# Softmax of the second block in five separately released pieces, with a third exponentials tile

## The chip, the core and the metric

One core of a Trainium2 chip runs the whole program. The metric is the device time of one execution in microseconds (us); a run's figure is the median of several executions. The engines are TensorE (PE: matmuls and transposes; its weight loads are listed as PEld), VectorE (DVE), ScalarE (ACT), GpSimd (POOL) and SyncE (SP, which issues the DMAs). Each engine works through its own list of instructions in order and waits on semaphores that the others raise.

## The reference, cut to what matters

The program is a first block of four layers (pooling, neighbourhood attention, convolution, pooling) and a second block of two layers, in fp32. The change touches the attention of the second block:

```python
def attend(q, k, v):
    s = jnp.einsum('bqkgd,btkd->bkgqt', q, k).astype(jnp.float32) * (HEAD_DIM ** -0.5)
    p = jax.nn.softmax(s, axis=-1).astype(v.dtype)
    return jnp.einsum('bkgqt,btkd->bqkgd', p, v)
```

There are 8 query heads of 64 columns, in pairs (4 pairs of 2 halves), 512 latent queries and 256 context tokens. The latent queries read all 768 keys. In the first of the two layers the 256 context queries are computed as well, and read the 256 context keys.

## The kernel before

`plan()` writes the whole program as one list of steps; each engine's part of `build_blocks` walks through that list and emits what the step means for it. So the order of the calls in `plan()` is the order of the work on every engine. Matmuls are made of three passes (high by high, low by high, high by low halves of fp32 values rounded to fp32r), so nearly every tile that TensorE reads has a rounded copy, made on ScalarE (`..._hi`), and a rest, made on VectorE (`..._lo`).

**A softmax item.** One item is one head and 128 queries: 4 x 2 x 4 = 32 items with 6 key tiles (128 x 768 scores), called n = 0 to 31, in each of the two layers. In the first layer 8 more items follow (n = 32 to 39), in which both halves of the context queries are taken together over 2 key tiles. What happens to item n, with the short names that the text uses:

- S(n), TensorE (L1160; L1147 for the last 8): scores into bank n % 2 of `scores`
- max(n), VectorE (L1738): negated maximum of each row
- exp(n), ScalarE (L1405): exponentials into an `EX` tile (`tmp4` for even n, `tmp2` for odd n), with the sums of rows
- inv(n), VectorE (L1758): the reciprocal of the sums
- scale(n), GpSimd (L880): the `EX` tile times the reciprocal
- T(n), TensorE (L1182; L1175 for the last 8): transposes of it into a turn buffer (there are two, `turns`)
- hi(n), ScalarE (L1389): the rounded transposed probabilities, `pt_hi`
- rest(n), VectorE (L1508, output `pt_lo`): their rest
- V, TensorE (L1204): the product with the values for two items at once, 18 matmuls of 256 columns, into the free end of the turn buffer of T
- outhi and outlo, ScalarE (L1414, `h_hi`) and VectorE (L1508, output `h_lo` from `turns`): the two halves of V's result

**The order of the items.** Step n plans S(n + 2), then (for even n from 4 on, and for n from 33 on at every step) V of an item some steps back, then T(n), then the `soft` step that `s_soft(n)` adds, and then outhi and outlo of V. TensorE's order over an even and an odd step is therefore S(m + 2), V, T(m), S(m + 3), T(m + 1). The `soft` step means on ScalarE hi(n), exp(n + 2), and on VectorE max(n + 2), rest(n), inv(n + 2). In what follows m is an even n with values, and a round is the way from T(m) to T(m + 2).

**The waits.** S(n + 2) waits until the whole `soft` step that read its bank before, the one that ends with inv(n), is done (`free_scores`). T(n) waits for scale(n). V and those T that no V precedes wait for the reader of the turn buffer two turns back (`free_turn`), which is outlo where there was a V and the `soft` step otherwise. outhi waits for all that VectorE has been given up to then, that is for inv(m + 2). max waits for all earlier VectorE and ScalarE steps.

```python
    sc[n].after, sc[n].both = [qk], qt == 4
```

Before the items, with the first two score tiles, the program makes `four2`, the second stage of a Fourier transform (L1239 on TensorE), which uses `tmp1` and `tmp3`. After them follows the output projection `xupd`, whose first tiles wait for the last outlo.

## Time and profile before

| | |
|---|---|
| time, 3 executions (us) | median 2754.66, 2753.6 to 2757.64 |
| the profiled execution: its time, its span (us) | 2755.6, 2753.8 |
| busy share of the span | PE 95%, weight loads 80%, DVE 62%, ACT 35%, POOL 6% |
| granted TensorE clock, mean of full speed | 0.974 |
| softmax items of the second block (us from the span's start) | about 1328 to 1465 and 2225 to 2341 |

Busy time of PE is not PE at its peak, since matmuls overlap and their ends are modelled. Idle time before an instruction stands in brackets behind it, with the instruction that released it. Where an engine's row begins before the row ahead of it has ended, the two overlap; the distance of two starts is then what the first costs the second.

### The profile page before, as it was taken

What the parts mean: (1) busy time and instruction counts of PE and PEld (TensorE: products, weight loads), DVE (VectorE), ACT (ScalarE), POOL (GpSimd) and SP (SyncE); (2) the same over time, 40 slices, a digit from 0 to 9 for tenths busy, and PEclk for the clock granted to TensorE, in tenths of its full rate; (3) what the DMA queues carried; (4) which work ended last, traced back from release to release, by engine and by line L of the source; (5) the groups of instructions that cost most, each with busy time, mean ns of one, the idle gap of its engine ahead of it and who ended that gap; (6) DMA issues with size and microseconds to landing.
All of it is one profiled execution on the core that took longest, in us unless ns stands there. A gap on an engine that the chain in (4) does not pass through costs nothing. (4 is left out here: it accounts for less than half of the span.)

```text
span 2753.8 us, 36222 instructions
## 1 busy us (share of the span) xinstructions
PE 2603.7 (95%) x14006; PEld 2199.4 (80%) x14006; DVE 1694.9 (62%) x2672; ACT 954.9 (35%) x1480; POOL 161.8 (6%) x92
## 2 busy tenths in 40 slices
PE   6999899999899989899899899999998989999999
PEld 3888688887778877778787788888887778888887
DVE  4987666666677988854567864444336456544433
ACT  3222444444332233433463322222223345333222
POOL 0000000000000000000461000000000036000000
PEclk9999999999999999999899999999999999999999
DMA  6243344343355624312002343333121110133232
GB/s 233 90 153 130 130 141 138 136 143 116 118 183 193 193 89 153 130 52 99 1 1 92 109 136 121 124 123 127 65 69 60 62 46 1 62 102 98 92 97 95
DMA packets 88539, 296.30 MB, mean 108 GB/s; under 512 B 10288, under 2 KB 13360, under 8 KB 87856
## 3 DMA queue, kind: packets, MB, share of 16 engines
q1 hardware_dynamic: 88368, 293.98, 32.2%
q8 instruction: 112, 1.84, 0.3%
q14 instruction: 59, 0.48, 0.1%
HBM read 291.85 MB, written 2.10 MB: 107 GB/s over the span
## 5 line engine op out<-in xcount | busy, mean ns | idle before, releaser
L932 PE MATMUL turns<-h_hi,w_hi 128*128 128x512 f32 (+1 forms) x2488 | 802.9, 366 | 34.1 <-DVE h_lo L1511 21.9
L932 PE MATMUL turns<-h_hi,w_lo 128*128 128x512 f32 (+1 forms) x2488 | 782.4, 357 | 0.0
L932 PE MATMUL turns<-h_lo,w_hi 128*128 128x512 f32 (+1 forms) x2488 | 780.2, 357 | 0.0
L932 PEld LDWEIGHTS turns<-h_hi,w_hi 128*128 128x128 f32 x2488 | 430.1, 192 | 122.7 <-DVE h_lo L1511 37.0
L1280 ACT ACTIVATE w_hi<-w_raw 128x1024 fp32r<-128x1024 f32 x300 | 316.1, 1054 | 531.0 <-PE turns L932 518.5
L932 PEld LDWEIGHTS turns<-h_lo,w_hi 128*128 128x128 f32 x2488 | 429.4, 192 | 68.2 <-issue 1.0
L932 PEld LDWEIGHTS turns<-h_hi,w_lo 128*128 128x128 f32 x2488 | 428.6, 191 | 68.4
L1508 DVE TENSOR_TENSOR w_lo<-w_raw,w_hi 128x1024 fp32r<-128x1024 f32 x300 | 366.5, 1222 | 93.4 <-ACT w_hi L1280 93.2
L1511 DVE SCALAR_TENSOR_TENSOR x_lat<-turns,modulation,x_lat 128x512 f32<-128x512 f32 (+1 forms) x121 | 86.1, 711 | 293.1 <-PE turns L932 290.2
L932 PE MATMUL turns<-m_hi,w_lo 128*128 128x512 f32 (+1 forms) x768 | 237.1, 358 | 0.0
L932 PE MATMUL turns<-m_hi,w_hi 128*128 128x512 f32 (+1 forms) x768 | 236.5, 357 | 0.0
L932 PE MATMUL turns<-m_lo,w_hi 128*128 128x512 f32 (+1 forms) x768 | 235.9, 356 | 0.0
L1522 DVE CUSTOM_DVE_ANT_0 ada_raw<-ada_raw,cond_rows,ada_bias 128x1024 f32<-128x1024 f32 x176 | 225.4, 1280 | 4.9 <-DMA ada_raw<-in_adapack 4.5
L1508 DVE TENSOR_TENSOR tmp<-tmp 128x768 f32<-128x768 f32 (+7 forms) x96 | 79.9, 832 | 227.7 <-ACT m_hi L1478 226.9
L880 POOL TENSOR_SCALAR tmp<-tmp,softmax_stats 128x768 f32<-128x768 f32 (+1 forms) x80 | 155.9, 1951 | 332.8 <-DVE softmax_stats L1758 332.5
L932 PEld LDWEIGHTS turns<-m_hi,w_hi 128*128 128x128 f32 x768 | 128.3, 188 | 23.4
L932 PEld LDWEIGHTS turns<-m_lo,w_hi 128*128 128x128 f32 x768 | 128.4, 188 | 22.9
L932 PEld LDWEIGHTS turns<-m_hi,w_lo 128*128 128x128 f32 x768 | 128.8, 188 | 22.1
L1477 ACT ACTIVATE tmp<-turns 128x768 f32<-128x768 f32 (+1 forms) x62 | 43.7, 706 | 277.0 <-PE turns L932 275.2
L1522 DVE CUSTOM_DVE_ANT_0 ada_acc<-ada_raw,cond_rows,ada_bias 128x1024 f32<-128x1024 f32 x88 | 112.7, 1280 | 2.5
L873 POOL MEMSET sk_hi<- 64x768 f32 x4 | 2.9, 737 | 1839.5 <-ACT gmlp_v L1467 1839.4
L1357 ACT ACTIVATE h_hi<-tmp,modulation 128x256 fp32r<-128x256 f32 (+1 forms) x128 | 70.9, 572 | 86.1 <-DVE tmp L1511 86.1
(252 smaller groups left out, 3321.5 us busy)
## 6 DMA issues: line engine op xcount, KB each, us to landing
w_raw<-in_wpack SPq DMA_DIRECT2D x300, 512.0 KB, 3.6
ada_raw<-in_adapack SPq DMA_DIRECT2D x176, 512.0 KB, 4.2
bias<-in_bias SPq DMA_DIRECT2D x64, 320.0 KB, 3.1
ada_first_a<-in_adapack SPq DMA_DIRECT2D x12, 512.0 KB, 8.7
x_lat<-in_xT SPq DMA_DIRECT2D x1, 2048.0 KB, 8.7
x_ctx<-in_ctxT SPq DMA_DIRECT2D x2, 1024.0 KB, 8.7
ada_first_b<-in_adapack SPq DMA_DIRECT2D x4, 512.0 KB, 14.8
cond_rows<-in_crow SPq DMA_DIRECT2D x4, 512.0 KB, 10.2
```

What stands on the lines that cost most here:

```text
L873: ins = pool.memset(x[1 - h][r, :].bitcast(F32), 0.0)
L880: ins = pool.tensor_scalar(ex, ex, ST[:, x.eb, 6 + j:7 + j], None, ALU.mult)
L932: ins = pe.matmul(dst[:, lo:lo + sz], w, x[:, lo:lo + sz], start=first and n == 0, stop=last and n == 2)
L1280: act.activation(Wh[:, w % 3, :], RAW[:, w % 2, :], ACT.Copy).then_inc(w_rounded, 1)
L1357: ins = act.activation(Hh[:, s.k, lo:lo + sz], src[:, lo:lo + sz], ACT.Identity, bias=MOD[:, s.sect, c, s.k:s.k + 1], scale=1.0)
L1477: chain(act.activation(T1[:, 0:t], ps[:, 0:t], ACT.Relu))
L1508: return dve.tensor_tensor(dst, x, y, op)
L1511: return dve.scalar_tensor_tensor(out=dst, in0=x, scalar=c, in1=y, op0=op0, op1=op1)
L1522: ins = dve.tensor_tensor_reduce(dump, ADR[:, n % 2, :], CROW[:, c, :], 0.5, ADAB[:, sect, k:k + 1], ALU.mult, ALU.add, MOD[:, sect, c, k: ...
```

## The change

The `soft` step of the second block becomes five kinds of steps: `smax` (max), `sexp` (exp), `sinv` (inv and scale), `shi` (hi) and `srest` (rest), and outhi becomes `pvhi`, a step of its own. Each is released by a semaphore of its own (`maxima_made`, `exponentials_made`, `sums_inverted`, `probabilities_scaled`, `probabilities_rounded`), in place of the counts of finished steps. A third `EX` tile (`tmp1`) is used in turn with the two, and `softmax_stats` has a third set. The first block's softmax keeps its `soft` steps. S(n + 2) now waits for exp(n) alone, exp(n + 2) waits for max(n + 2) and T(n - 1), and rest(n - 1) is made in step n. The diff, cut to its core:

```diff
@@ -498,38 +498,55 @@
 
         def group(n):
             return n // 2 if n < n_full else n - n_full // 2
-        sc, tr, pv_of, soft = {}, {}, {}, {}
-
-        def s_soft(n):
-
-            soft[n] = add("soft", na=False)
-            soft[n].scores, soft[n].trans = sc.get(n + 2), tr.get(n)
-            for x in (soft[n].scores, soft[n].trans):
-                if x is not None:
-                    x.reader = soft[n]
+        sc, tr, pv_of, rests, inverted = {}, {}, {}, {}, set()
+
+        def s_exp(n):
+            if n in sc:
+                add("smax").scores = sc[n]
+                e = add("sexp", first=n < 3)
+                e.scores, e.trans = sc[n], tr.get(n - 3)
+
+        def s_inv(n):
+            if n in sc and n not in inverted:
+                add("sinv").scores = sc[n]
+                inverted.add(n)
+
+        def s_hi(n):
+            add("shi").trans = tr[n]
+
+        def s_rest(n):
+            if n in tr:
+                sc[n].reader = tr[n].reader = rests[n] = add("srest")
+                rests[n].trans = tr[n]
 
         def s_scores(n):
             if n < len(todo):
                 m, half, qt, nk = todo[n]
-                sc[n] = add("scores", na=False, layer=L, pair=m, half=half, qt=qt, st=n % 2, eb=n % 2, nk=nk)
+                sc[n] = add("scores", na=False, layer=L, pair=m, half=half, qt=qt, st=n % 2, eb=n % 3, nk=nk)
                 sc[n].after, sc[n].both = [qk], qt == 4
 
         def s_pv(n):
             mm = add("pvmm", nk=todo[n][3])
             mm.pt = group(n) % 2
-            mm.after = [soft[n + (n < n_full)], vt]
+            mm.after = [rests[n + (n < n_full)], vt]
             return mm
 
         def s_pv_out(n, of):
             m, half, qt, nk = todo[n]
-            pv_of[m] = of.reader = add("pv", na=False, pair=m, tile=m, half=half, q0=qt * P)
+            add("pvhi", na=False, tile=m, half=half, q0=qt * P).of = of
+            if of.kind == "trans":
+                s_hi(of.nth)
+            pv_of[m] = add("pv", na=False, pair=m, tile=m, half=half, q0=qt * P)
             pv_of[m].of = of
+            if of.kind == "pvmm":
+                of.reader = pv_of[m]
 
 
         mix = []
         for m in range(2):
             s_scores(m)
-            s_soft(m - 2)
+            s_exp(m)
+            s_inv(m)
             s = add("four2", m=m, T=T, has_turn=True)
             s.after = ab
             mix.append(s)
@@ -542,13 +559,22 @@
                 values = n - 3 if n == n_full + 1 else n - 2
             if values is not None:
                 s_pv(values).in_turn = True
-            tr[n] = add("trans", na=False, eb=n % 2, col=n % 2 * P if n < n_full else 0, nk=todo[n][3], has_turn=True, qt=todo[n][2])
+            tr[n] = add("trans", na=False, eb=n % 3, col=n % 2 * P if n < n_full else 0, nk=todo[n][3], has_turn=True, qt=todo[n][2])
             tr[n].pt, tr[n].both = group(n) % 2, n >= n_full
             tr[n].in_turn = values is not None
-            tr[n].after = [soft[n - 2]]
-            s_soft(n)
+            tr[n].scores = sc[n]
             if values is not None:
+                s_exp(n + 2)
+                s_inv(n + 1)
+                s_rest(n - 1)
+                tr[n].nth = n
                 s_pv_out(values, tr[n])
+            else:
+                s_rest(n - 1)
+                s_hi(n)
+                s_exp(n + 2)
+                s_inv(n + 1)
+        s_rest(len(todo) - 1)
         for n in (len(todo) - 2, len(todo) - 1) if both else (len(todo) - 4, len(todo) - 2):
             mm = s_pv(n)
             mm.has_turn = True
@@ -696,7 +722,7 @@
-        EX, PADDED = [T4, T2], [U, T3]
+        EX, PADDED = [T4, T2, T1], [U, T3]
...
@@ -872,9 +901,9 @@
-                if s in n_scaled:
+                if s.kind == "sinv":
                     x = s.scores
-                    pool.wait_ge(dve_done, s.d1)
+                    pool.wait_ge(sums_inverted, nth_soft[x])
...
@@ -1133,6 +1162,9 @@
                     if s.na and s.n0:
                         pe.wait_ge(na_scores_read, s.n0)
                         last_scores[0] = s
+                    elif last_scores[s.st] in nth_soft and last_scores[s.st].layer == s.layer:
+                        pe.wait_ge(exp_made, nth_soft[last_scores[s.st]])
+                        last_scores[s.st] = s
                     else:
                         free_scores(s.st, s)
...
@@ -1165,7 +1197,7 @@
                         free_scores(1, s)
                         dst = SP_[:, 1, :]
                     else:
-                        pe.wait_ge(ex_scaled, n_scaled[s.after[0]])
+                        pe.wait_ge(ex_scaled, nth_soft[s.scores])
                         if not s.in_turn:
                             free_turn(s)
                         dst = PS[:, b, :]
@@ -1376,42 +1408,42 @@
+                elif s.kind == "sexp":
+                    x = s.scores
+                    st, ex, nk = ST[:, x.eb, :], EX[x.eb], x.nk * P
+                    if s.trans is not None:
+                        act.wait_ge(turn_mm, s.trans.turn + 1)
+                    act.wait_ge(max_made, nth_soft[x])
+                    for j in range(1 + x.both):
+                        part = slice(j * nk, j * nk + nk)
+                        ins = act.activation(ex[:, part], SP_[:, x.st, part], ACT.Exp, bias=st[:, 2 + j:3 + j], scale=1.0,
+                                             accum_out=st[:, 4 + j:5 + j])
+                    ins.then_inc(exp_made, 1)
+                elif s.kind == "shi":
+                    x = s.trans
+                    act.wait_ge(turn_mm, x.turn + 1)
+                    wide = P * (1 + x.both)
+                    act.activation(PTh[x.pt][:, 0:x.nk, x.col:x.col + wide],
+                                   PS[:, x.turn % 2, 0:x.nk * wide].rearrange("p (n q) -> p n q", q=wide), ACT.Copy).then_inc(pt_rounded, 1)
...
+                elif s.kind == "pvhi":
+                    r = slice(64 * s.half, 64 * s.half + 64)
+                    give(act.activation(Hh[r, s.tile, s.q0:s.q0 + 256], ps[r, TT:TT + 256], ACT.Copy))
@@ -1719,46 +1751,51 @@
+                elif s.kind == "smax":
+                    x = s.scores
+                    nk, w = x.nk * P, 1 + x.both
+                    scores_in(x.st, x)
+                    src = SP_[:, x.st, 0:nk * w].rearrange("p (j k) -> p j k", k=nk) if x.both else SP_[:, x.st, 0:nk]
+                    dve.tensor_reduce(ST[:, x.eb, 2:2 + w], src, AX.X, ALU.max, negate=True).then_inc(max_made, 1)
+                elif s.kind == "sinv":
+                    x = s.scores
+                    w = 1 + x.both
+                    dve.wait_ge(exp_made, nth_soft[x])
+                    dve.reciprocal(ST[:, x.eb, 6:6 + w], ST[:, x.eb, 4:4 + w]).then_inc(sums_inverted, 1)
+                elif s.kind == "srest":
+                    y = s.trans
+                    dve.wait_ge(turn_mm, y.turn + 1)
+                    dve.wait_ge(pt_rounded, nth_pt[y])
+                    wide = P * (1 + y.both)
+                    done(rest(PTl[y.pt][:, 0:y.nk, y.col:y.col + wide],
+                              PS[:, y.turn % 2, 0:y.nk * wide].rearrange("p (n q) -> p n q", q=wide),
+                              PTh[y.pt][:, 0:y.nk, y.col:y.col + wide]))
                 elif s.kind == "soft":
...
@@ -1768,6 +1805,8 @@
                         take()
                         done(rest(blocks(Ol[r, s.tile, :], s.q0), paired(PVT[r, :]), blocks(Oh[r, s.tile, :], s.q0)))
                     else:
+                        if s.of.kind == "trans":
+                            dve.wait_ge(pt_rounded, nth_pt[s.of])
                         take()
                         done(rest(Hl[r, s.tile, q], ps[r, TT:TT + 256], Hh[r, s.tile, q]))
                 elif s.kind == "spgate":
```

What this does to VectorE's list, in the middle of the first layer's items (names as in the list above; L1758 or L1764 is inv, L1738 or L1759 max, and of L1508 or L1540 the rows with pt_lo are rest, those with h_lo outlo). Before: inv(m + 2), outlo(m), max(m + 3), rest(m + 1), inv(m + 3), max(m + 4), rest(m + 2), inv(m + 4).

```order
L1758 RECIPROCAL softmax_stats_82<-softmax_stats_82 128x1 [waits piece_for_dve]
L1508 TENSOR_TENSOR h_lo_55<-turns,h_hi_54 64x256 [waits turn_mm,piece_for_dve,dve_done,act_done]
L1738 TENSOR_REDUCE softmax_stats_82<-scores 128x1 [waits score_mm1,dve_done,act_done]
L1508 TENSOR_TENSOR pt_lo1_112<-turns,pt_hi1_111 128x6x128 [waits piece_for_dve,turn_mm]
L1758 RECIPROCAL softmax_stats_82<-softmax_stats_82 128x1 [waits piece_for_dve]
L1738 TENSOR_REDUCE softmax_stats_82<-scores 128x1 [waits score_mm0,dve_done,act_done]
L1508 TENSOR_TENSOR pt_lo0_93<-turns,pt_hi0_92 128x6x128 [waits piece_for_dve,turn_mm]
```

And in the changed kernel, outlo(m), rest(m), max(m + 3), inv(m + 2), max(m + 4), inv(m + 3), rest(m + 1), outlo(m + 2):

```order
L1540 TENSOR_TENSOR h_lo_55<-turns,h_hi_54 64x256 [waits probabilities_rounded,turn_mm,piece_for_dve,dve_done,act_done]
L1540 TENSOR_TENSOR pt_lo1_112<-turns,pt_hi1_111 128x6x128 [waits turn_mm,probabilities_rounded,dve_done,act_done]
L1759 TENSOR_REDUCE softmax_stats_82<-scores 128x1 [waits score_mm1]
L1764 RECIPROCAL softmax_stats_82<-softmax_stats_82 128x1 [waits exponentials_made]
L1759 TENSOR_REDUCE softmax_stats_82<-scores 128x1 [waits score_mm0]
L1764 RECIPROCAL softmax_stats_82<-softmax_stats_82 128x1 [waits exponentials_made]
L1540 TENSOR_TENSOR pt_lo1_112<-turns,pt_hi1_111 128x6x128 [waits turn_mm,probabilities_rounded,dve_done,act_done]
L1540 TENSOR_TENSOR h_lo_55<-turns,h_hi_54 64x256 [waits probabilities_rounded,turn_mm,piece_for_dve,dve_done,act_done]
```

rest(m) stood ahead of inv(m + 2) and behind max(m + 2); now outlo(m) is ahead of it, and max(m + 3) stands between it and inv(m + 2).

ScalarE's list (L1389 or L1426 is hi, L1405 or L1419 exp, L1414 or L1446 outhi). Before, from hi(m + 1) on: hi(m + 1), exp(m + 3), hi(m + 2), exp(m + 4), outhi(m + 2).

```order
L1389 ACTIVATE pt_hi0_92<-turns 128x6x128 [waits turn_mm]
L1405 ACTIVATE tmp2_63,softmax_stats_82<-scores,softmax_stats_82 128x768 [waits piece_for_act,score_mm1]
L1389 ACTIVATE pt_hi1_111<-turns 128x6x128 [waits turn_mm]
L1405 ACTIVATE tmp4_65,softmax_stats_82<-scores,softmax_stats_82 128x768 [waits piece_for_act,score_mm0]
L1414 ACTIVATE h_hi_54<-turns 64x256 [waits turn_mm,act_done,dve_done]
```

Changed, from outhi(m) on (x2 is hi(m) and hi(m + 1)), exp(m + 3), exp(m + 4), outhi(m + 2):

```order
L1446 ACTIVATE h_hi_54<-turns 64x256 [waits turn_mm]
L1426 ACTIVATE pt_hi1_111<-turns 128x6x128 [waits turn_mm] x2
L1419 ACTIVATE tmp2_63,softmax_stats_82<-scores,softmax_stats_82 128x768 [waits maxima_made,turn_mm]
L1419 ACTIVATE tmp1_62,softmax_stats_82<-scores,softmax_stats_82 128x768 [waits maxima_made,turn_mm]
L1446 ACTIVATE h_hi_54<-turns 64x256 [waits turn_mm]
```

outhi(m) has moved from behind hi(m) and exp(m + 2) to ahead of hi(m), and no longer waits for VectorE; exp(m + 4) has moved ahead of hi(m + 2). The lists of TensorE and GpSimd have the same instructions in the same order as before, on three tiles in turn.

## Rows read from the trace of the kernel before

**Rows 1.** Page: span, busy time by engine; POOL's operation by tile
```profile
span 2753.8 us, 36222 instructions
...
L880 POOL TENSOR_SCALAR tmp<-tmp,softmax_stats x80: 924/2207/2212, 1330.8 to 2332.0; 128x768 f32<-128x768 f32 x64, 128x256 f32<-128x256 f32 x16
```

**Rows 2.** Stretches: second layer's items; a low-clock stretch; just ahead of the second layer's items
```profile
core 0: us, PE busy (x) PEld busy (x) DVE busy (x) ACT busy (x) POOL busy (x), PEclk, DMA share, GB/s
2260.00:2330.00 70.00, 64.89 (x470) 58.73 (x471) 50.21 (x81) 43.98 (x81) 49.84 (x23) 1.00 0.00 1
1339.00:1349.00 10.00, 6.73 (x23) 5.49 (x24) 6.72 (x11) 5.70 (x10) 4.90 (x3) 0.53 0.01 2
2220.00:2240.00 20.00, 15.93 (x81) 13.38 (x79) 11.61 (x19) 6.94 (x13) 4.41 (x2) 1.00 0.00 1
```

**Rows 3.** Timeline (start us, us, engine, line, op, tiles), odd T, 11 rounds apart
```profile
1361.85 0.87 PE L1182 MATMUL turns<-ident,tmp 128*128 128x128 f32 x6 [0.39 <-POOL tmp L880]
...
1430.27 0.88 PE L1182 MATMUL turns<-ident,tmp 128*128 128x128 f32 x6 [0.35 <-POOL tmp L880]
```

**Rows 4.** Timeline: one round in the second layer, with its first odd T
```profile
2260.02 0.87 PE L1182 MATMUL turns<-ident,tmp 128*128 128x128 f32 x6 [0.39 <-POOL tmp L880]
...
2322.29 0.15 DVE L1758 RECIPROCAL softmax_stats<-softmax_stats 128x1 f32<-128x1 f32 x1
2322.47 0.38 ACT L1414 ACTIVATE h_hi<-turns 64x256 fp32r<-64x256 f32 x1 [0.28 <-DVE softmax_stats L1758]
...
2322.99 0.43 DVE L1508 TENSOR_TENSOR h_lo<-turns,h_hi 64x256 fp32r<-64x256 f32 x1 [0.55 <-ACT h_hi L1414]
...
2323.50 0.96 DVE L1738 TENSOR_REDUCE softmax_stats<-scores 128x1 f32<-128x768 f32 x1
...
2323.67 0.28 PE L1204 MATMUL turns<-pt_hi,v_hi 128*128 128x256 f32 x1
...
2324.49 0.96 DVE L1508 TENSOR_TENSOR pt_lo<-turns,pt_hi 128x768 fp32r<-128x768 f32 x1
2324.55 0.91 ACT L1405 ACTIVATE tmp<-scores,softmax_stats 128x768 f32<-128x768 f32 x1 [0.86 <-DVE softmax_stats L1738]
...
2325.58 0.16 DVE L1758 RECIPROCAL softmax_stats<-softmax_stats 128x1 f32<-128x1 f32 x1
2325.83 0.81 PE L1182 MATMUL turns<-ident,tmp 128*128 128x128 f32 x6
...
2325.84 2.21 POOL L880 TENSOR_SCALAR tmp<-tmp,softmax_stats 128x768 f32<-128x768 f32 x1 [1.10 <-DVE softmax_stats L1758]
...
2326.68 0.81 ACT L1389 ACTIVATE pt_hi<-turns 128x768 fp32r<-128x768 f32 x1 [1.13 <-PE turns L1182]
...
2327.59 0.96 DVE L1508 TENSOR_TENSOR pt_lo<-turns,pt_hi 128x768 fp32r<-128x768 f32 x1 [0.80 <-ACT pt_hi L1389]
2328.10 0.87 PE L1182 MATMUL turns<-ident,tmp 128*128 128x128 f32 x6 [0.41 <-POOL tmp L880]
...
2328.47 0.15 DVE L1758 RECIPROCAL softmax_stats<-softmax_stats 128x1 f32<-128x1 f32 x1
...
2329.01 0.81 ACT L1389 ACTIVATE pt_hi<-turns 128x768 fp32r<-128x768 f32 x1
```

**Rows 5.** Timeline: neighbouring rows on ScalarE and on VectorE, second layer
```profile
2240.04 0.96 DVE L1738 TENSOR_REDUCE softmax_stats<-scores 128x1 f32<-128x768 f32 x1
...
2240.91 0.95 DVE L1508 TENSOR_TENSOR pt_lo<-turns,pt_hi 128x768 fp32r<-128x768 f32 x1
...
2254.42 0.38 ACT L1414 ACTIVATE h_hi<-turns 64x256 fp32r<-64x256 f32 x1 [0.28 <-DVE softmax_stats L1758]
...
2254.70 0.79 ACT L1389 ACTIVATE pt_hi<-turns 128x768 fp32r<-128x768 f32 x1
```

**Rows 6.** Timeline: two of the last 8 items, first layer
```profile
1454.05 0.66 PE L1175 MATMUL turns<-ident,tmp 128*128 128x128 f32 x4
...
1455.18 0.38 ACT L1414 ACTIVATE h_hi<-turns 64x256 fp32r<-64x256 f32 x1 [0.23 <-DVE softmax_stats L1758]
...
1457.12 0.66 PE L1175 MATMUL turns<-ident,tmp 128*128 128x128 f32 x4
```

More of the change, by code:

```diff
@@ L110, in ends_in @@
 def ends_in(s):
-    if s.kind in ("upart", "early", "scores", "trans", "pvmm", "back", "cond_rows"):
+    if s.kind in ("upart", "early", "scores", "trans", "pvmm", "back", "cond_rows", "smax", "sexp", "shi", "sinv", "pvhi"):
         return None
@@ L744, in build_blocks @@
         na_scores = [s for s in by_kind["scores"] if s.na]
-        n_scaled = {s: n + 1 for n, s in enumerate(s for s in by_kind["soft"] if not s.na and s.scores is not None)}
+        nth_soft = {s: n + 1 for n, s in enumerate(s for s in by_kind["scores"] if not s.na)}
+        nth_pt = {s: n + 1 for n, s in enumerate(s for s in by_kind["trans"] if not s.na)}
         na_pv_end = [s for s in by_kind["pv"] if s.na][-1]
@@ L1302, in _ @@
                 prev = s
-                if s is None or s.kind in ("cond_rows", "upart", "early", "adacol", "pool", "pads", "spgate", "scores", "trans", "pvmm", "back", "final", "gnorm", "gain") or (s.kind == "adape" and s.sect):
+                if s is None or s.kind in ("cond_rows", "upart", "early", "adacol", "pool", "pads", "spgate", "scores", "trans", "pvmm", "back", "final", "gnorm", "gain", "smax", "sinv", "srest") or s.kind == "pv" and not s.na or (s.kind == "adape" and s.sect):
                     continue
@@ L1310, in _ @@
                     load_table(ACT.Sqrt)
-                by_piece = s.behind is not None or s.ev == "poolmix" or s.kind == "ntile" or s.kind == "nstat" and s.tok is not None or s.kind == "soft" and not s.na and s.trans is not None
+                by_piece = s.behind is not None or s.ev == "poolmix" or s.kind == "ntile" or s.kind == "nstat" and s.tok is not None or s.kind in ("sexp", "shi", "pvhi") and not s.first
                 if s.temps is not None:
@@ L1381, in _ @@
                     if x is not None:
[L1382 to L1390 removed]
+                        scores_in(1, x)
+                        give(act.activation(PTh[x.pt][:, 0:x.nk, x.col:x.col + P],
+                                            SP_[:, 1, 0:x.nk * P].rearrange("p (n q) -> p n q", q=P), ACT.Copy))
                     x = s.scores
@@ L1726, in _ @@
                         st, ex, nk = ST[:, x.eb, :], EX[x.eb], x.nk * P
[L1727 to L1738 removed]
+                        scores_in(0, x)
+                        dve.wait_ge(bias_in[x.n0 % 3], 16 * (x.n0 // 3 + 1))
+                        s0 = score_at(x.qt)[0]
+                        bias = BIAS[x.n0 % 3][:, 0:nk]
+                        dve.tensor_tensor_reduce(ex[:, 0:nk], SP_[:, 0, s0:s0 + nk], bias, -1.0, 3.0e38, ALU.add, ALU.min,
+                                                 st[:, 2:3]).then_inc(na_scores_read, 1)
                     y = s.trans
                     if y is not None:
[L1742 to L1747 removed]
+                        scores_in(1, y)
                         take()
[L1749 to L1752 removed]
+                        ins = rest(PTl[y.pt][:, 0:y.nk, y.col:y.col + P], SP_[:, 1, 0:y.nk * P].rearrange("p (n q) -> p n q", q=P),
+                                   PTh[y.pt][:, 0:y.nk, y.col:y.col + P])
+                        if x is not None:
                             ins.then_inc(na_rest_made, 1)
@@ L1756, in _ @@
                         take()
-                        w = 1 + x.both
-                        ins = dve.reciprocal(st[:, 6:6 + w], st[:, 3:4] if x.na else st[:, 4:4 + w])
-                        if s.na:
-                            chain(ins)
-                            ins = dve.tensor_scalar(ex[:, 0:nk], ex[:, 0:nk], st[:, 6:7], None, ALU.mult)
+                        chain(dve.reciprocal(st[:, 6:7], st[:, 3:4]))
+                        ins = dve.tensor_scalar(ex[:, 0:nk], ex[:, 0:nk], st[:, 6:7], None, ALU.mult)
                     done(ins)
```

58 lines of the change are left out of this document (8 added, 50 removed).

## Prediction

> **What bounds the kernel now.** I read the page first: TensorE is busy for 95% of the span, and GpSimd's only large work is the scaling of the exponentials, 64 of 2.21 us and 16 shorter ones [rows 1]. So the change acts in two short stretches, some 137 us in the first layer and 116 us in the second, and everything else should stay. Then the stretches by window: in the middle of the second layer's items TensorE is at 64.9 of 70 us at the full clock, GpSimd at 49.8, VectorE at 50.2, ScalarE at 44.0 [rows 2]. No engine is full; something goes round in a loop. Then the timeline, to find it. The odd T are 68.42 us apart over 11 rounds in the first layer [rows 3], which is 6.22 us a round, and 68.08 us in the second [rows 4], which is 6.19; I use 6.20.
>
> The reader should see this loop in one round [rows 4]: inv 2322.29, outhi 2322.47 (it waited for inv), outlo 2322.99 (it waited for outhi), V 2323.67 (it waits for outlo, since that empties the turn buffer), T(m) 2325.83, hi 2326.68, rest 2327.59, inv 2328.47. The distances are 0.18, 0.52, 0.68, 2.16, 0.85, 0.91 and 0.88, together 6.18, the round. Inside it TensorE has only one visible gap, 0.41 us before the odd T, which waits for GpSimd, so its own work is at most about 5.8 us a round; the weight loads, which idle a little longer there, suggest 5.5.
>
> **What the change takes out of this loop.** outhi no longer waits for inv, and S no longer waits for inv but for exp. Instructions are neither added nor removed; five semaphores take the place of counts, and `tmp1` joins as a tile. That loop is cut: TensorE is not held by it.
>
> **What it puts in.** VectorE's list now reads outlo(m), rest(m), max(m + 3), inv(m + 2). outlo(m) waits for hi(m), which ScalarE makes after outhi(m), and both wait for T(m). inv(m + 2) releases scale(m + 2), and that releases T(m + 2). exp(m + 2) was ready long ago, yet its reciprocal stands in the list behind three instructions that it does not need. Step by step, start to start:
>
> - T(m), released by GpSimd, to outhi(m): 0.91, from T 2328.10 to hi 2329.01 [rows 4]
> - outhi(m) to hi(m): 0.28 [rows 5]
> - hi(m) to outlo(m): 0.91, as from hi 2326.68 to rest 2327.59 [rows 4]
> - outlo(m) to rest(m): 0.51, as from outlo 2322.99 to max 2323.50, where the second also waits for the first to be complete [rows 4]
> - rest(m) to max(m + 3): 0.88, as from rest 2327.59 to inv 2328.47 [rows 4]
> - max(m + 3) to inv(m + 2): 0.87, as from max to rest [rows 5]
> - inv(m + 2) to scale(m + 2): 0.26, from 2325.58 to 2325.84 [rows 4]
> - scale(m + 2) to T(m + 2): 2.26, from 2325.84 to 2328.10 [rows 4]
>
> Sum 6.88 us, against 6.20: **+0.68 us a round**. max(m + 3) is not late itself: S(m + 3) follows T(m) on TensorE at once. The second scaling of a round is queued behind the first on GpSimd, 4.5 us for both, inside 6.88. TensorE, ScalarE and GpSimd all have room in a round of 6.88, so nothing else is above it.
>
> Rounds: values come at n = 4, 6, ..., 30, so from T(4) to T(30) there are 13 in each layer, 26 x 0.68 = 17.7 us.
>
> Start of the items, in each layer: before, inv(2) follows max(2) by the way over exp, 1.05 + 1.03 = 2.08 us (max 2323.50, exp 2324.55, inv 2325.58, rows 4). Changed, rest(0) and max(3) stand between them: 0.87 + 0.88 + 0.87 = 2.62. That is +0.54, twice 1.1 us. exp(2) writes `tmp1`, which the Fourier step used, but it waits for that step's end now as before: nothing.
>
> The last 8 items of the first layer, 3.07 us each [rows 6]: outhi loses its wait for inv, 0.23 idle [rows 6], but hi now stands between outhi and outlo, at most 0.28 + 0.91 in place of 0.52 [rows 4, 5], +0.67; their tiles are smaller. So each is between -0.23 and +0.44; I take +0.2 for 7 items, 1.4 us. The round in which full and small items meet has a shorter scaling, and I leave it at nothing (between -0.3 and +0.7).
>
> What follows, the output projection, starts on the last outlo; no work there covers a delay, since TensorE has nothing else to do. Weights: SP's loads wait for splits that stand behind these steps in VectorE's list, but there are no units among the items, so no transfer moves against its user.
>
> Sum: 17.7 + 1.1 + 1.4 = 20.2 us. The profiled execution took 2755.6 us, 0.9 more than the median of the runs, so 2775.8 on its scale and **2774.9 us** on that of the median.
>
> Bounds of the round: with 0.85 after T (an even T that did not wait for GpSimd, 2325.83 to 2326.68) and 0.42 after outlo (its own length) it is 6.73; with 0.99 for each of the two places behind rest and behind max (max 2323.50 to rest 2324.49) and ten per cent on the rest it is about 7.3. Times 26: +14 to +29 us, and with the other terms 2769 to 2786. I stay with 6.88 because every term of it has a row of the same two engines.
>
> The trace shows that a VectorE instruction which waits for the one ahead costs more: the outlo of 0.43 us takes 0.51 until the next may start, where a rest of 0.96 takes only 0.88 [rows 4]. The Trainium skill says otherwise ("VectorE: DVE Perf Modes", The DRAIN you can't avoid): a semaphore after each operation costs nothing extra over one behind the last. By that rule outlo(m) to rest(m) would be as much shorter than the operation as the others are, 0.35, the round 6.72, and the whole 2771 us; the sum above goes by the rows.
>
> **The rivals.**
>
> Faster: TensorE becomes the bound. The old loop really is cut, and if the new hold did not bind, a round would fall to TensorE's own 5.5 to 5.8 us: -0.4 to -0.7, 26 times, 2737 to 2745 us. For it: the gap of 0.41 us ahead of each odd T, and that outhi, outlo and V stand idle for inv today. Against it: the new list holds inv(m + 2) behind max(m + 3), and the loop's 6.88 would have to lose over 0.68 us before it is below 6.20. It decides at that point, for instance if hi(m) were not waited for by outlo(m). 8 in 100.
>
> No change: the new loop comes out within 0.2 us of the old one. The links behind T and behind outlo would have to be at their shortest and max(m + 3) would have to be hidden too. This includes that the pieces run in another order than the lists show, for which I see nothing. 2750 to 2760 us, 7 in 100.
>
> Slower still: the clock. When TensorE idled ahead of the first layer's T(1), its granted clock fell to the lower level, 0.53 of full speed on average over 10 us [rows 2], which is 1.2 GHz in place of 2.4. In a round of 6.88 us TensorE has 1.1 to 1.4 us of gaps in two places, against 0.4 to 0.7 in one. At the lower level its own work of 5.5 would be 11 us, 4 us over the round. One such spell in six rounds would add 4 x 4 us: 2791 us; in every second round 2825. Against it: at 15.9 us busy of 20 ahead of the second layer's items the clock stayed at 1.00 [rows 2], and a round of 6.88 has the same share, 80%. The Trainium skill ("TensorE: Matmul & The Clock Gate", What's actually happening) has a hardware block that passes half the clock's pulses after idleness. By that rule this rival comes only if the gaps of about a microsecond count as idleness. 9 in 100.
>
> **How the numbers follow.** The forecast has 76 in 100, with 2769 to 2786 us of its own. The range reaches further up, to the clock's first step, and down by the same caution about the terms: 2763 to 2791 us, which leaves out the two rivals on the other side and most of the clock's long tail. Changes under about 0.2%, 5.5 us, can't be told from none here. Slower by more than that: 76 + 9 = 85 in 100. Within it 7, faster 8.
>
> **What would show it.** In the changed profile the odd T should be about 6.9 us apart over the rounds of both layers, with GpSimd's two scalings of a round back to back and then idle for some 2.4 us. The idle time of GpSimd should be ended by an inv that started 0.88 us behind a max and right at its end, not by an exp. Both T of a round should wait for GpSimd, some 0.9 us the even and 0.6 the odd. outlo should be released by hi, not by outhi. V should no longer wait for outlo. The rest of the kernel should have the same length on either side of the items. I am wrong in the loop if rounds are under 6.5 us or if inv starts late behind exp; in the clock if the items' stretches show less than 0.95 of the full clock outside the start; in the scope if time is gained or lost outside these two stretches.

## The result, and the profile after

| | before | changed |
|---|---|---|
| time (us) | 2757.64, 2753.6 to 2758.2, 5 runs | 2774.92, 2773.35 to 2777.62, 5 runs |
| ratio of the times | | 1.0068, interval 1.0054 to 1.0082 |
| span of the profiled execution (us) | 2753.8 | 2773.1 |
| round of the full items, layer 1 / layer 2 (us) | 6.22 / 6.19 | 7.06 / 7.06 |
| first to last reciprocal, layer 1 / layer 2 (us) | 127.5 / 100.0 | 139.4 / 109.7 |

The change makes the kernel slower by 0.7%. The time is the one forecast, 2774.9 us, to within 0.1 us. Part of that is luck. The two stages of the items grew by 11.9 + 9.7 = 21.6 us where 20.2 were forecast, the spans by 19.3, and before ran 3 us above its first median when both were timed side by side, which leaves 17.3 us between the medians. In the table of the experiments, the kernel with the changed order and two tiles had one execution of 3243.77 us at a granted clock of 0.744; its time there is the median of the other five.

The page of the changed kernel, with its span, the busy time by engine and the group of GpSimd's scaling; it answers to [rows 1]:

```profile
span 2773.1 us, 36174 instructions
...
PE 2606.2 (94%) x14006; PEld 2192.9 (79%) x14006; DVE 1688.9 (61%) x2672; ACT 953.7 (34%) x1480; POOL 161.0 (6%) x92
...
L909 POOL TENSOR_SCALAR tmp<-tmp,softmax_stats 128x768 f32<-128x768 f32 (+1 forms) x80 | 155.1, 1951 | 356.8 <-DVE softmax_stats L1764 356.8
```

The same group on the page of before:

```profile
L880 POOL TENSOR_SCALAR tmp<-tmp,softmax_stats 128x768 f32<-128x768 f32 (+1 forms) x80 | 155.9, 1951 | 332.8 <-DVE softmax_stats L1758 332.5
```

The scaling costs what it did (80 instructions, 155.1 us for 155.9). GpSimd waits longer ahead of it, 356.8 us for 332.8, and still for inv. By stretches, 70 us in each layer, as [rows 2]:

```profile
core 0: us, PE busy (x) PEld busy (x) DVE busy (x) ACT busy (x) POOL busy (x), PEclk, DMA share, GB/s
1360.00:1430.00 70.00, 60.11 (x419) 52.09 (x418) 42.44 (x69) 38.41 (x70) 43.74 (x20) 1.00 0.00 1
2270.00:2340.00 70.00, 60.17 (x420) 52.18 (x418) 42.31 (x71) 38.52 (x70) 43.88 (x20) 1.00 0.00 1
```

Every engine does less in 70 us than in [rows 2] (TensorE 60.2 for 64.9, VectorE 42.3 for 50.2), and the clock is full in both: the same work, waiting longer. What it waits for is in the timeline, one round of the second layer, start and length in us, with what ended the idle time in brackets. These rows answer to [rows 4]:

```profile
2279.35 0.90 ACT L1419 ACTIVATE tmp<-scores,softmax_stats 128x768 f32<-128x768 f32 x1
...
2280.76 0.87 PE L1214 MATMUL turns<-ident,tmp 128*128 128x128 f32 x6 [0.76 <-POOL tmp L909]
...
2281.67 0.38 ACT L1446 ACTIVATE h_hi<-turns 64x256 fp32r<-64x256 f32 x1 [1.32 <-PE turns L1214]
...
2282.07 0.81 ACT L1426 ACTIVATE pt_hi<-turns 128x768 fp32r<-128x768 f32 x1
...
2282.94 0.88 PE L1214 MATMUL turns<-ident,tmp 128*128 128x128 f32 x6 [0.26 <-POOL tmp L909]
2283.11 0.43 DVE L1540 TENSOR_TENSOR h_lo<-turns,h_hi 64x256 fp32r<-64x256 f32 x1 [2.53 <-ACT pt_hi L1426]
...
2283.63 0.96 DVE L1540 TENSOR_TENSOR pt_lo<-turns,pt_hi 128x768 fp32r<-128x768 f32 x1
...
2284.51 0.95 DVE L1759 TENSOR_REDUCE softmax_stats<-scores 128x1 f32<-128x768 f32 x1
2285.37 0.15 DVE L1764 RECIPROCAL softmax_stats<-softmax_stats 128x1 f32<-128x1 f32 x1
...
2285.62 4.39 POOL L909 TENSOR_SCALAR tmp<-tmp,softmax_stats 128x768 f32<-128x768 f32 x2 [2.73 <-DVE softmax_stats L1764]
...
2286.47 0.90 ACT L1419 ACTIVATE tmp<-scores,softmax_stats 128x768 f32<-128x768 f32 x1
...
2287.88 0.87 PE L1214 MATMUL turns<-ident,tmp 128*128 128x128 f32 x6 [0.75 <-POOL tmp L909]
```

Read it as the loop that was foretold: T 2280.76, outhi +0.91, hi +0.40, outlo +1.04, rest +0.52, max +0.88, inv +0.86, scaling +0.25, T +2.26, together 7.12. Other rounds have 0.28 for the hi and take 6.97; two of the one kind follow two of the other, and the mean over ten rounds is 7.06. The row of inv says the most: it has no idle time in brackets and starts right at the end of a max. Its own exponentials are long made. They are the row of 2279.35 (those at 2286.47 are for the next round), and with the 1.03 from exp to inv [rows 4] they were complete at 2280.4, 5.0 us ahead of this inv. VectorE's only long idle time is ahead of outlo (2.53 us), GpSimd's is 2.73 us ahead of its pair of scalings.

Where the 21.6 us lie, by the starts of the 1st, 6th, 32nd and last reciprocal of each layer: the first five items took 21.7 and 18.6 us before, 21.1 and 18.4 changed; the 13 rounds from the 6th to the 32nd took 81.8 and 81.4, now 91.2 and 91.2; the eight last items of the first layer took 24.1, now 27.1. So -0.7, +19.3 and +3.0, worked out before rounding. The rows of after for the first layer:

```profile
1332.98 0.17 DVE L1764 RECIPROCAL softmax_stats<-softmax_stats 128x1 f32<-128x1 f32 x1 [1.14 <-ACT tmp L1419]
...
1354.12 0.15 DVE L1764 RECIPROCAL softmax_stats<-softmax_stats 128x1 f32<-128x1 f32 x1
...
1445.34 0.16 DVE L1764 RECIPROCAL softmax_stats<-softmax_stats 128x1 f32<-128x1 f32 x1 [0.46 <-ACT tmp L1419]
...
1472.39 0.17 DVE L1764 RECIPROCAL softmax_stats<-softmax_stats 128x2 f32<-128x2 f32 x1
```

### The profile page after: what moved, and what is told of

Same layout as the page of the kernel before. It is cut to its first block and busy times, and to the rows that moved or that the text cites. A ratio compares the mean times of both kernels' runs of the same rounds, so it can differ in the third digit from the quotient of the medians.

```text
span 2773.1 us, 36174 instructions
## 1 busy us (share of the span) xinstructions
PE 2606.2 (94%) x14006; PEld 2192.9 (79%) x14006; DVE 1688.9 (61%) x2672; ACT 953.7 (34%) x1480; POOL 161.0 (6%) x92
## 5 line engine op out<-in xcount | busy, mean ns | idle before, releaser
L1540 DVE TENSOR_TENSOR w_lo<-w_raw,w_hi 128x1024 fp32r<-128x1024 f32 x300 | 366.3, 1221 | 96.9 <-ACT w_hi L1312 96.6
L1540 DVE TENSOR_TENSOR tmp<-tmp 128x768 f32<-128x768 f32 (+7 forms) x96 | 79.9, 832 | 227.7 <-ACT m_hi L1510 226.9
L909 POOL TENSOR_SCALAR tmp<-tmp,softmax_stats 128x768 f32<-128x768 f32 (+1 forms) x80 | 155.1, 1951 | 356.8 <-DVE softmax_stats L1764 356.8
L1389 ACT ACTIVATE h_hi<-tmp,modulation 128x256 fp32r<-128x256 f32 (+1 forms) x128 | 70.9, 571 | 85.1 <-DVE tmp L1543 85.1
```

Source lines behind the costliest of these rows:

```text
L909: ins = pool.tensor_scalar(ex, ex, ST[:, x.eb, 6 + j:7 + j], None, ALU.mult)
L1389: ins = act.activation(Hh[:, s.k, lo:lo + sz], src[:, lo:lo + sz], ACT.Identity, bias=MOD[:, s.sect, c, s.k:s.k + 1], scale=1.0)
L1540: return dve.tensor_tensor(dst, x, y, op)
```

## The experiments

The theory: the round is set by the loop T, outhi, hi, outlo, rest, max(m + 3), inv(m + 2), scaling, because inv(m + 2), whose exponentials are long made, stands behind three instructions that it does not need. The rivals: the finer waits and signals cost time themselves; the third tile costs time or does nothing; or another order of resources (TensorE, ScalarE) sets 7.06. "Round" is the mean distance of the reciprocals over ten rounds, given for layer 1 / layer 2, and "stages" the distance from the first to the last reciprocal of each layer.

| kernel | time (us) | ratio to before | round | stages |
|---|---|---|---|---|
| reciprocal ahead of max, steps without values | 2746.66 | 0.9971 (0.9958 to 0.9984) | 6.20 / 6.20 | 126.7 / 98.9 |
| reciprocal early, steps with values | 2748.26 | 0.9975 (0.9961 to 0.9989) | 6.11 / 6.11 | 125.7 / 98.2 |
| max of the odd items twice | 2803.57 | 1.0172 (1.0156 to 1.0188) | 7.92 / 7.96 | 153.6 / 123.9 |
| max of the even items twice | 2782.17 | 1.0095 (1.0079 to 1.0112) | 7.06 / 7.06 | 141.7 / 111.4 |
| changed order, two tiles | 2796.69 | 1.0165 (1.0149 to 1.0180) | 7.99 / 8.02 | 153.4 / 121.8 |
| pieces in the order of before | 2739.37 | 0.9952 (0.9940 to 0.9963) | 6.13 / 6.13 | 122.9 / 97.3 |
| the same with two tiles | 2744.10 | 0.9963 (0.9944 to 0.9982) | 6.13 / 6.13 | 122.8 / 98.5 |
| both repairs, hi ahead of outhi | 2744.32 | 0.9960 (0.9945 to 0.9975) | 6.04 / 6.04 | 122.8 / 97.1 |

The kernel before, timed beside them, had medians of 2754.92 (first four), 2754.19 (three) and 2755.26 (order of before with two tiles).

### The reciprocal ahead of the maximum

```diff
                 s_rest(n - 1)
                 s_hi(n)
-                s_exp(n + 2)
                 s_inv(n + 1)
+                s_exp(n + 2)
```

> At the steps without values inv(n + 1) and its scaling are planned ahead of max(n + 2) in place of behind it; nothing else differs from the changed kernel. Held-reciprocal theory: the loop T(m), outhi, hi, outlo, rest, max, inv, scale, T(m + 2), which the changed kernel's profile shows at 7.04 us, loses max's 0.88, so rounds come to about 6.16, about the old 6.20, and the time goes down by some 23 us from the changed kernel, to between 2748 and 2757. Rival, GpSimd's two scalings back to back set the round: they are still neighbours, rounds stay near 7 and the time within 4 us of the changed kernel. Rival, the five semaphores themselves cost the time: no change either.

Measured: 2746.66 us, 1.3 us below the expected range, and a round of 6.20. Two steps change places in the list, and the whole loss is gone, and 8 us more. Of these 8 us the stages account for 1.9; the rest lies outside the items, where traces differ by as much (below). The timeline shows that the other links of the loop stayed:

```profile
2284.89 0.43 DVE L1540 TENSOR_TENSOR h_lo<-turns,h_hi 64x256 fp32r<-64x256 f32 x1 [1.61 <-ACT pt_hi L1426]
2285.40 0.96 DVE L1540 TENSOR_TENSOR pt_lo<-turns,pt_hi 128x768 fp32r<-128x768 f32 x1
...
2286.28 0.15 DVE L1764 RECIPROCAL softmax_stats<-softmax_stats 128x1 f32<-128x1 f32 x1
2286.35 1.80 DVE L1759 TENSOR_REDUCE softmax_stats<-scores 128x1 f32<-128x768 f32 x2
2286.53 4.39 POOL L909 TENSOR_SCALAR tmp<-tmp,softmax_stats 128x768 f32<-128x768 f32 x2 [1.87 <-DVE softmax_stats L1764]
...
2288.79 0.88 PE L1214 MATMUL turns<-ident,tmp 128*128 128x128 f32 x6
```

inv now stands 0.88 behind rest, and both maxima of the round come after it, outside the loop. The round lost 0.86 us, the one max. T still comes 2.26 us behind the start of the scaling, but TensorE shows no idle time ahead of it any more: V ends just then. The loop and TensorE's own way to T are now about level.

### The reciprocal early at steps with values

```diff
                 s_exp(n + 2)
                 s_inv(n + 1)
+                s_inv(n + 2)
                 s_rest(n - 1)
```

> At the steps with values inv(m + 2) is planned right behind inv(m + 1), ahead of rest(m - 1), outlo(m), rest(m) and max(m + 3); VectorE waits there for exp(m + 2), about 1 us. Held-reciprocal theory: the hold is gone altogether; the next longest way goes through outlo, rest, max(m + 3), exp(m + 3), inv(m + 3) and is about 6.0 us a round. That is about 1.0 less than in the changed kernel, 26 rounds, 2745 to 2753 us, a few us below the kernel before. Rival, GpSimd's pair of scalings or the semaphores: no change from the changed kernel. Rival, VectorE's own wait for exp costs what the hold cost: between 2760 and 2775.

Measured: 2748.26 us, a round of 6.11 where the estimate had 6.0. The reciprocal is now released by its own exponentials, ahead of T:

```profile
2281.53 0.16 DVE L1765 RECIPROCAL softmax_stats<-softmax_stats 128x1 f32<-128x1 f32 x1 [0.25 <-ACT tmp L1420]
...
2281.93 0.82 PE L1215 MATMUL turns<-ident,tmp 128*128 128x128 f32 x6
...
2282.41 0.17 DVE L1765 RECIPROCAL softmax_stats<-softmax_stats 128x1 f32<-128x1 f32 x1 [0.72 <-ACT tmp L1420]
...
2285.82 0.19 PEld L1237 LDWEIGHTS turns<-pt_hi,v_hi 128*128 128x128 f32 x1 [0.17 <-DVE pt_lo L1541]
...
2288.08 0.82 PE L1215 MATMUL turns<-ident,tmp 128*128 128x128 f32 x6
```

The held reciprocal is out of the loop altogether. What is left in the longer rounds is V, T, outhi, hi, outlo, rest, and V again, since V writes the turn buffer that outlo and rest of T(m) must have emptied. From T 2281.93 on that is 0.85 + 0.40 + 1.05 + 0.51 + 1.11 to V and 2.23 to the next T, together 6.15. In the shorter rounds of 6.00, V waits for nothing and TensorE has one visible gap, 0.20 us ahead of the odd T; the mean is 6.11. This is not the way over max, exp and inv that the expectation names. So the cut of the first loop was not wrong, only beside the point: with the hold removed the gain is there, 0.08 to 0.11 us a round.

### A dose: one maximum twice

```diff
+                    if not x.both and x.qt % 2 == 1:
+                        dve.tensor_reduce(ST[:, x.eb, 0:w], src, AX.X, ALU.max, negate=True)
                     dve.tensor_reduce(ST[:, x.eb, 2:2 + w], src, AX.X, ALU.max, negate=True).then_inc(max_made, 1)
```

The odd items' maximum is in the supposed loop, the even items' (with `== 0` in place of `== 1`) is not. Both add the same 32 instructions over the two layers to the same engine.

> max(n) of odd n below 32 is computed twice, the first time into two unused columns of the statistics: one VectorE instruction of 0.96 us (0.88 from start to start) more a round, in the place between rest(m) and inv(m + 2). Held-reciprocal theory: all of it lies in the loop; rounds come to 7.92 us, about 23 us over the changed kernel and a little more at the start of the items, 2797 to 2804. Rival, GpSimd's queue or TensorE sets the round: VectorE has some 2 us idle a round, so less than 5 us more.

> The same doubling, for even n: the same amount of VectorE work a round, but behind inv(m + 2), where the loop has left VectorE already. Held-reciprocal theory: rounds stay at 7.04; only the start of the items may grow, 0 to 4 us over the changed kernel, 2773 to 2780. Rival, VectorE's sum of work sets the time: 23 us more, as for odd n.

Measured: the odd maximum adds 0.86 and 0.90 us to the round (7.92 / 7.96; layer 2 has a single round of 8.33 in it), its own 0.87, and the kernel takes 48.65 us more than before; the even one adds nothing to the round (7.06 / 7.06). The copy of the odd one in the timeline, between rest and inv:

```profile
2287.42 0.96 DVE L1540 TENSOR_TENSOR pt_lo<-turns,pt_hi 128x768 fp32r<-128x768 f32 x1
...
2288.29 0.95 DVE L1760 TENSOR_REDUCE softmax_stats<-scores 128x1 f32<-128x768 f32 x1
2289.16 0.95 DVE L1761 TENSOR_REDUCE softmax_stats<-scores 128x1 f32<-128x768 f32 x1
2290.02 0.15 DVE L1766 RECIPROCAL softmax_stats<-softmax_stats 128x1 f32<-128x1 f32 x1
...
2290.27 4.39 POOL L909 TENSOR_SCALAR tmp<-tmp,softmax_stats 128x768 f32<-128x768 f32 x2 [3.45 <-DVE softmax_stats L1766]
```

The even copy made the whole longer all the same, 27.3 us over the before beside it where the changed kernel had 17.3, and 2 us more than was expected at its upper end. Its stages grew by 2.3 and 1.7 us over the changed kernel. That is the first five items, where the loop does not run yet (24.3 and 21.0 us for 21.1 and 18.4), less 0.9 us in the rounds behind them. The other 6 us lie outside the items. Same instruction, same engine, same number: 0.87 us a round in one place and nothing in the other. A load on VectorE as such is excluded as the cause.

### The changed order with two tiles

```diff
-                e.scores, e.trans = sc[n], tr.get(n - 3)
+                e.scores, e.trans = sc[n], tr.get(n - 2)
...
-        EX, PADDED = [T4, T2, T1], [U, T3]
+        EX, PADDED = [T4, T2], [U, T3]
```

(and `n % 2` in place of `n % 3` twice)

> The changed order with two exponentials tiles instead of three, so that the exponentials of n+2 wait for the transposes of n instead of n-1. Theory (the third tile is what lets the exponentials run ahead of the transposes in the new order; without it the loop is transposes, 0.9, exponentials of the same buffer, 1.05, reciprocal, scaling of 2.26, and all of it twice a round): round near 7.9, so 26 rounds of 0.85 more than the changed kernel's 7.06, 2793 to 2802. Rival (the third tile does nothing here either, since the held reciprocal sets the pace in any case): round 7.06 and 2772 to 2778.

Measured: 2796.69 us, a round of 8.0, as expected, but not by the path that the expectation gives:

```profile
2289.62 0.87 PE L1214 MATMUL turns<-ident,tmp 128*128 128x128 f32 x6 [0.76 <-POOL tmp L909]
...
2290.54 0.90 ACT L1419 ACTIVATE tmp<-scores,softmax_stats 128x768 f32<-128x768 f32 x1 [2.25 <-PE turns L1214]
...
2291.55 0.38 ACT L1446 ACTIVATE h_hi<-turns 64x256 fp32r<-64x256 f32 x1
```

The exponentials wait for T(m) and stand ahead of outhi(m) on ScalarE, so outhi comes 1.93 us behind T instead of 0.91; from there on the loop is that of the changed kernel, held reciprocal and all (8.14 us from T 2289.62 to the next at 2297.76). The third tile, with the wait for the T one step further back that it allows, is what lets this order run its exponentials ahead. My expectation had the size right and the mechanism wrong.

### The pieces in the order of before

```diff
+            s_hi(n)
+            s_exp(n + 2)
+            s_rest(n)
+            s_inv(n + 2)
             if values is not None:
-                s_exp(n + 2)
-                s_inv(n + 1)
-                s_rest(n - 1)
-                tr[n].nth = n
                 s_pv_out(values, tr[n])
-            else:
-                s_rest(n - 1)
-                s_hi(n)
-                s_exp(n + 2)
-                s_inv(n + 1)
```

outhi waits for rest(n) here, and outlo is the last reader of the turn buffer again.

> Keeps the five pieces with their semaphores and the third tile, but puts them on VectorE and ScalarE in the order of the kernel before (hi, exponentials, maximum, rest, reciprocal for n+2, then the output); the high half of the output now waits for the rest of the same tile and no longer for the reciprocal. Theory (only the order costs, through the reciprocal that is held back behind a maximum inside the loop): the round is 6.20 less the reciprocal's 0.2 to 0.3 between rest and output, 6.0 to 6.2, and the whole some 3 us under the kernel before, 2748 to 2757. Rival A (the finer waits, semaphores and signals of the pieces themselves cost about a tenth of a microsecond each, some 0.8 a round): round near 7.0 and 2770 to 2776. Rival B (the third tile costs, because its scaling or exponentials go slower in that buffer): round above 6.5.

Measured: 2739.37 us, a round of 6.13, 0.5% under before. It is faster than was expected. All five semaphores and the third tile are in it, so they cost nothing that shows: rivals A and B fall. The loop of [rows 4] is back, with outhi released by rest instead of by the reciprocal:

```profile
2265.52 0.81 ACT L1422 ACTIVATE pt_hi<-turns 128x768 fp32r<-128x768 f32 x1 [1.22 <-PE turns L1210]
...
2266.46 0.96 DVE L1536 TENSOR_TENSOR pt_lo<-turns,pt_hi 128x768 fp32r<-128x768 f32 x1 [1.11 <-ACT pt_hi L1422]
...
2267.34 0.15 DVE L1760 RECIPROCAL softmax_stats<-softmax_stats 128x1 f32<-128x1 f32 x1
2267.45 0.38 ACT L1442 ACTIVATE h_hi<-turns 64x256 fp32r<-64x256 f32 x1 [0.24 <-DVE pt_lo L1536]
...
2267.96 0.42 DVE L1536 TENSOR_TENSOR h_lo<-turns,h_hi 64x256 fp32r<-64x256 f32 x1 [0.47 <-ACT h_hi L1442]
...
2268.31 0.94 DVE L1755 TENSOR_REDUCE softmax_stats<-scores 128x1 f32<-128x768 f32 x1
```

rest to outhi is 0.99 us where rest to reciprocal to outhi was 0.88 + 0.18 = 1.06 [rows 4]. The size was underestimated: 3 us were expected, 14.8 measured. Its stages are 7.3 us shorter than those of before: 2.7 in the 26 rounds, 3.1 in the first five items of the two layers, 1.5 in the last eight. The start was not thought of at all. Which of the finer waits gave it was not taken apart, but one is visible in the rows: max no longer waits for VectorE's earlier work, and starts 0.34 to 0.46 us behind outlo and mostly 0.08 behind inv, where before it took 0.50 to 0.52 and 0.24 to 0.26. The other 7.5 us lie outside the items, and are taken up below.

### The same with two tiles

The edit is that of the two tiles above, on this kernel.

> The five pieces in the order of the kernel before, and two exponentials tiles instead of three. Theory (in this order hi(n) stands ahead of the exponentials of n+2 on ScalarE and waits for the transposes of n itself, so a third tile can release nothing): round 6.13 and the stages as with three tiles, 122.9 and 97.3 us, the whole 2737 to 2747. Rival (the third tile carries part of what this order gained): round 6.2 or more, stages 125 and 99 or longer, 2745 to 2756.

Measured: 2744.10 us, with the same round of 6.13 and stages of 122.8 and 98.5. The third tile does nothing in this order in the rounds; of the second layer's stage 1.2 us stay unexplained. It is needed by the changed order alone.

### Both repairs, and hi ahead of the output

```diff
-            add("pvhi", na=False, tile=m, half=half, q0=qt * P).of = of
             if of.kind == "trans":
                 s_hi(of.nth)
+            add("pvhi", na=False, tile=m, half=half, q0=qt * P).of = of
```

on top of the two moves of the reciprocal.

> The two repairs together (reciprocal of n+2 right behind that of n+1 at a step with values; reciprocal ahead of the exponentials' maximum at a step without) and, new, hi of the transposes ahead of the high half of the output on ScalarE at a step with values. Theory (the round of the repaired order of 6.11 is values 2.17, transposes to output high .85, to hi .40, to output low 1.05, to rest .35 to .50, to values 1.1): the new chain is transposes to hi .91, to output high .71, to output low .55 to .9, rest .5, values 1.1, so 5.95 to 6.1, and with the start and the last eight items gained 1 to 3 us under the 2748 of the first repair: 2743 to 2750. Rival (TensorE itself, 95% busy in that stretch, is the bound already): round stays 6.10 and 2747 to 2751. Rival 2 (output low waits for both and comes later than before): round 6.2 or more, 2750 to 2756.

Measured: 2744.32 us, a round of 6.04, the shortest of all, so TensorE alone did not set 6.11. What sets 6.04 was not taken apart. The links read T to hi 0.86, to outhi 0.71, to outlo 0.49, to rest 0.51. Its stages (122.8 and 97.1) are level with the pieces in the order of before. Between these two the medians do not decide, since their stages agree within 0.3 us; both beat both kernels.

## Why the prediction was right

**The bound before and the loop removed.** Right. With the hold taken away, rounds of 6.04 to 6.20 show that the old loop of 6.20 was only just above what comes next. The faster rival's price, a round of 5.5 to 5.8, did not come in any of them: once the hold is gone, the way over outhi, hi, outlo and rest is at 6.11 already.

**The new loop.** Right in every link. That inv stands behind max in the loop is shown by removal (-0.86 us a round), by dose in the loop (+0.86 to +0.90) and by the same dose outside it (0); the other links are read from the trace, where each is released by the one ahead. The signs listed came: one pair of scalings and then 2.6 to 2.7 us idle, both T waiting for GpSimd, outlo released by hi, inv at the end of a max. The odd T came 7.0 to 7.1 apart, not 6.9; the even T wait 0.70 to 0.77 us for GpSimd, where 0.9 was said, the odd 0.26, where 0.6 was said. V no longer waits for outlo, as foretold, but its first weights wait 0.16 us for rest, which stands right behind outlo; that wait is off the loop.

**The mis-sized term** is "hi(m) to outlo(m): 0.91". It is 1.04 and 1.02 in the two kinds of round: the row hi to rest [rows 4] does not carry over to outlo. In the second place "outhi(m) to hi(m): 0.28" is 0.28 in the one kind and 0.40 in the other, 0.34 on the mean. Together 0.18, and 26 times that is 4.7 us: 6.88 becomes 7.06. The 13 rounds of a layer came out at +9.4 and +9.8 us between their reciprocals, against 8.8 forecast. That is less than 13 times the difference of the rounds, mainly since the first round of this stretch took 7.15 us before and 6.68 changed. The terms of the total were off by +1.6 us (rounds), +1.6 (last eight items) and -1.8 (start). Against their sum of +1.4 stand -2.3 us outside the items, -2.0 from the profiled executions to the medians and +3.0 from the other median of before. That these come to 0.1 is the luck in it.

**The upper bound** of the round is added up wrongly: 0.99 in two places and ten per cent on the other terms give 7.6 us, not 7.3, and so some 2794 us, above the end of the range.

**The link outlo to rest**, 0.51 by the row, was weighed against the Trainium skill's rule ("VectorE: DVE Perf Modes", The DRAIN you can't avoid), by which the semaphore adds nothing. The changed kernel shows 0.50 to 0.52, behind an outlo of 0.43, where rest waits for outlo to be complete. The row held. The 0.35 exists too: with the pieces in the order of before, max does not wait for VectorE and starts 0.35 us behind outlo (2267.96 to 2268.31 above), 0.46 in other rounds. So the instruction that waits for outlo starts 0.05 to 0.17 us later than the one that does not, and here the measurement differs from the rule.

**The last eight items.** +0.2 each was forecast, +0.37 came (3.0 in eight). Here my working changed only the outlo. In the trace of the changed kernel exp(n + 2) stands ahead of outhi(n), and max(n + 2) behind outlo of the item before, which makes a loop of its own:

```profile
1458.87 0.69 DVE L1759 TENSOR_REDUCE softmax_stats<-scores 128x2 f32<-128x512 f32 x1
...
1459.94 0.47 ACT L1419 ACTIVATE tmp<-scores,softmax_stats 128x256 f32<-128x256 f32 x1 [1.75 <-DVE softmax_stats L1759]
...
1460.85 0.37 ACT L1446 ACTIVATE h_hi<-turns 64x256 fp32r<-64x256 f32 x1
1461.12 0.59 ACT L1426 ACTIVATE pt_hi<-turns 128x512 fp32r<-128x512 f32 x1
...
1461.93 0.42 DVE L1540 TENSOR_TENSOR h_lo<-turns,h_hi 64x256 fp32r<-64x256 f32 x1 [1.58 <-ACT pt_hi L1426]
1462.27 0.67 DVE L1759 TENSOR_REDUCE softmax_stats<-scores 128x2 f32<-128x512 f32 x1
```

That is 1.07 + 0.91 + 0.27 + 0.81 + 0.34 = 3.40 us an item, for 3.07. This loop is read from one trace; no run took it apart.

**The start of the items.** +0.54 a layer was forecast, -0.5 and -0.1 came. The hold is there, but something gave more back; which of the finer waits it is stays open.

**The clock.** The rival needed a share of 80% to be too little. It was 86% (60.1 of 70 us), and the granted clock was 1.00 in both stretches, and 1.00 even at 54.4 of 70 us, 78%, with two tiles. Means of 0.97 and 0.98 were seen in two other stretches, but the low clock in them lies outside the rounds, at the start of the items (first row, odd maximum twice, right behind 4 us in which TensorE was busy for 1.49) and behind the last reciprocal (second row, pieces in the order of before):

```profile
2270.00:2274.00 4.00, 4.00 (x17) 3.61 (x16) 2.68 (x3) 2.13 (x4) 0.91 (x1) 0.50 0.00 0
...
2320.00:2330.00 10.00, 7.83 (x50) 7.29 (x49) 2.76 (x4) 2.64 (x5) 1.78 (x1) 0.83 0.00 1
```

The rounds beside them, 2280 to 2340 and 2270 to 2320, were granted 1.00. The Trainium skill's gate ("TensorE: Matmul & The Clock Gate", What's actually happening), by which idleness halves the pulses, fits these two places; the gaps inside the rounds, 0.7 to 1.6 us ahead of an even T, did not set it off.

**Outside the items** nothing was to change, and 2.3 us were gained there. The code between the layers ran 2.9 us faster in the changed trace, as two weight splits show, first those of before, then the same two in the changed kernel:

```profile
1575.11 1.22 DVE L1508 TENSOR_TENSOR w_lo<-w_raw,w_hi 128x1024 fp32r<-128x1024 f32 x1
...
2088.38 1.22 DVE L1508 TENSOR_TENSOR w_lo<-w_raw,w_hi 128x1024 fp32r<-128x1024 f32 x1
```

```profile
1586.04 1.22 DVE L1540 TENSOR_TENSOR w_lo<-w_raw,w_hi 128x1024 fp32r<-128x1024 f32 x1
...
2096.46 1.22 DVE L1540 TENSOR_TENSOR w_lo<-w_raw,w_hi 128x1024 fp32r<-128x1024 f32 x1
```

The distance is 513.27 us before and 510.42 changed, and it is 2.1 to 2.9 us shorter than before in all the other traces. There is one trace of before, so whether it is that execution or the kernel stays open. From the last reciprocal of layer 1 to the first of layer 2 it is 773.8 us before and 767.9 changed, but 773.7 again with the even maximum twice, which has the changed kernel's code there: so 5.9 us between two traces need no difference in the code. Ahead of the items, 1216 us from the start, the other traces are between 8.4 us ahead of before and 1.5 behind it, in kernels that are the same there. This is why the table gives stages: a difference of a few microseconds between two medians here says less than one of the stages.

## What to carry to other kernels

Cutting a wait out of a loop pays only after the new in-order list of each engine has been read for what stands ahead of the instruction that others wait for. Here a 0.15 us reciprocal held up GpSimd and TensorE from behind a 0.87 us maximum, and exchanging the two gave back 1% of the kernel's time (from 1.0068 to 0.9971 of before). To find out whether an instruction is in the loop, make it twice: here the round grew by its length in the one place and not at all in the other.

## What was not expected of the hardware

hi released a waiting rest 0.91 to 0.95 us after its own start, but a waiting outlo, which follows a hi that stands directly behind outhi, only after 1.01 to 1.05 us, although hi takes 0.8 us either way. The neighbour ahead is not the reason: once, with the pieces in the order of before, a hi directly behind outhi (2322.77, 0.28 us behind it) released a rest after 0.92 us (2323.69). So it is something in outlo, which waits for outhi's signal as well as for hi's; what, was not separated. A version in which outlo does not wait for hi was not tried.

max, in the same place of VectorE's list, starts later where it waits for the work ahead of it: behind outlo 0.50 to 0.52 us after outlo's start for 0.34 to 0.46, and behind inv 0.24 to 0.26 us for mostly 0.08 (the kernel before against the pieces in the order of before). The max of before waits for ScalarE's steps as well, which had ended by then; that it is the wait for VectorE alone was not separated.
